# Second mixer's x turned unscaled inside the down product ahead of it, with its root applied where projections leave their banks

**Profile.** How to read it: one execution, slowest core, us unless ns; L and a number is a source line. 1 busy time by engine, 2 the same in 40 slices (tenths; PEclk the granted TensorE clock), 3 DMA queues, 4 the chain that set the end, 5 groups by cost and what they waited for, 6 DMA issues and landing times.

```text
span 1506.2 us, 24185 instructions
## 1 busy us (share of the span) xinstructions
PE 1438.4 (95%) x9464; PEld 1318.7 (88%) x9464; DVE 935.6 (62%) x1342; ACT 745.0 (49%) x1005; POOL 48.6 (3%) x90
## 2 busy tenths in 40 slices
PE   7999978899988999999999999999998999999997
PEld 6899978899987888889998888788887999988886
DVE  4555676655555665668756565666657378766655
ACT  5656553143344544455755444454443438554443
POOL 0000000100000000000020000100000000000000
PEclk9999989999998999999999999999999999999999
DMA  8433420154543545545165555465553410355552
GB/s 314 141 132 125 162 106 28 55 184 176 187 151 128 196 172 202 187 165 180 40 245 182 205 186 179 162 230 198 191 195 140 168 57 2 140 182 193 197 195 84
DMA packets 34053, 239.65 MB, mean 159 GB/s; under 512 B 3962, under 2 KB 4106, under 8 KB 5952
## 3 DMA queue, kind: packets, MB, share of 16 engines
q1 hardware_dynamic: 32544, 232.02, 43.3%
q0 software_dynamic: 1440, 6.67, 1.4%
HBM read 237.07 MB, written 1.08 MB: 158 GB/s over the span
## 4 chain that ended last, share of the span: by engine, by line
PE 78%; DVE 4%; ACT 1%; issue 1%; POOL 0%; POOLq 0%; DVEq 0%; ACTq 0%
PE ps L672 20%; PE ps L643 12%; PE ps L644 12%; PE ps L645 11%; PE ps L675 11%; PE ps L876 2%; PE ps L899 2%; PE ps L1133 1%; PE ps L886 1%; PE ps L585 1%; DVE low L384 1%; ACT high L378 1%; PE ps L2394 1%; PE ps L2386 1%; PE ps L2398 1%
## 5 line engine op out<-in xcount | busy, mean ns | idle before, releaser
L384 DVE TENSOR_TENSOR low<-raw,high 128x2048 fp32r<-128x2048 f32 (+1 forms) x193 | 437.3, 2267 | 241.6 <-ACT high L378 241.2
L378 ACT ACTIVATE high<-raw 128x2048 fp32r<-128x2048 f32 (+1 forms) x193 | 364.1, 1888 | 45.9 <-PE ps L645 40.5
L672 PE MATMUL ps<-nt,high 128*128 128x512 f32 x1344 | 335.8, 392 | 0.0
L672 PEld LDWEIGHTS ps<-nt,high 128*128 128x128 f32 x1344 | 244.2, 189 | 46.3 <-issue 0.9
L643 PE MATMUL ps<-nt,high 128*128 128x256 f32 x696 | 201.0, 289 | 5.7 <-DVE nt L473 4.7
L644 PE MATMUL ps<-nt,high 128*128 128x256 f32 x696 | 199.4, 287 | 0.0
L645 PE MATMUL ps<-nt,low 128*128 128x256 f32 x696 | 199.3, 286 | 0.0
L675 PEld LDWEIGHTS ps<-nt,low 128*128 128x128 f32 x1344 | 183.3, 190 | 13.1
L675 PE MATMUL ps<-nt,low 128*128 128x256 f32 x1344 | 187.4, 282 | 0.0
L643 PEld LDWEIGHTS ps<-nt,high 128*128 128x128 f32 x696 | 136.2, 196 | 6.9 <-DVE low L384 4.3
L644 PEld LDWEIGHTS ps<-nt,high 128*128 128x128 f32 x696 | 136.3, 196 | 0.0
(11 more groups left out here) (370 smaller groups left out, 2281.9 us busy)
## 6 DMA issues: line engine op xcount, KB each, us to landing
raw<-in_stream SPq DMA_DIRECT2D x217, 1024.0 KB, 4.8
late<-in_w POOLq DMA_DIRECT2D x1, 2048.0 KB, 9.0
scr<-bias_by_distance POOLq DMA_DIRECT2D x1, 2048.0 KB, 13.0
scr<-in_mem SPq DMA_DIRECT2D x2, 512.0 KB, 4.8
x<-in_x SPq DMA_DIRECT2D x1, 1024.0 KB, 8.8
out<-xs SPq DMA_DIRECT2D x2, 512.0 KB, 2.6
row<-in_row SPq DMA_DIRECT2D x1, 588.0 KB, 10.5
con<-in_con SPq DMA_DIRECT2D x1, 577.0 KB, 9.7
```

The costliest lines, as they stand in the source:

```text
L378: nc.scalar.activation(high[t % SLOTS][:, 0:n], raw[t % SLOTS][:, 0:n], ACT.Copy).then_inc(w_high, 1)
L384: nc.vector.tensor_tensor(low[t % SLOTS][:, 0:n], raw[t % SLOTS][:, 0:n], high[t % SLOTS][:, 0:n].bitcast(F32), ALU.subtract).then_inc(w_l ...
L672: nc.tensor.matmul(r3(bank, 2), wt[0][:, k, col:col + P], nt[:, :, k, :], start=k == 0, stop=False, skip_group_check=True)
```

**Starting point.**

| | before |
|---|---|
| time, median of 3 runs | 1506.0 us (1505.91 to 1506.61) |
| the profiled execution's own time | 1508.06 us |
| its span in the profile | 1506.2 us |
| PE (matmuls) busy | 1438.4 us, 95% |
| PEld (weight loads) busy | 1318.7 us, 88% |
| DVE (VectorE) busy | 935.6 us, 62% |
| ACT (ScalarE) busy | 745.0 us, 49% |
| POOL (GpSimd) busy | 48.6 us, 3% |
| mean granted TensorE clock | 0.982 |

**Task.**

```python
def _rmsnorm(x, g):
    y = x * lax.rsqrt(jnp.mean(x * x, axis=-1, keepdims=True) + EPS)
    return y * g

for i in range(DEPTH_2):
    h = h + 0.5 * swiglu(rmsnorm(h, ffn_norm_a[i]), ffn_a_w_gate[i], ffn_a_w_up[i], ffn_a_w_down[i])
    m = rmsnorm(h, mix_norm[i])
    if i % N_MIXERS == 0:
        h = h + mla_mixer(m, ...)
    else:
        h = h + nsa_mixer(m, ...)
    h = h + 0.5 * swiglu(rmsnorm(h, ffn_norm_b[i]), ffn_b_w_gate[i], ffn_b_w_up[i], ffn_b_w_down[i])

def nsa_mixer(h, rel_bias, w_in, ...):
    q, k_c, v_c, k_s, v_s, k_w, v_w, g = jnp.split(h @ w_in, cuts, axis=-1)
    gates = jax.nn.sigmoid(g)
    ...
```

**Change tried.** The norm `mx1` joins the late norms: x is turned unscaled inside the last down product of FFN 2, the root is spread over the partitions by two small matmuls after `nkc`, and VectorE and ScalarE multiply by it where they read the projections' banks. The reads of q and of the gate's input go from ScalarE to VectorE; the sigmoid stays on ScalarE. For all FFNs that are followed by a late norm, the second of the two weight splits is put behind the updates of x, the turn of the second token tile's first half comes after quarter 2 instead of with the first token tile's, and ScalarE squares the first token tile between its two groups of turned chunks.

```diff
--- before.py
+++ after.py
@@ -419,7 +419,6 @@
             "yc": (as3(sw["y"], TT), 4, None, yth[:, 2], ytl[:, 2]),
             "ya": (as3(dn["kt"], TT), 4, None, yth[:, 0], ytl[:, 0]),
             "mly": (as3(ml["y"], TT), 8, None) + NTY,
-            "mx1": (xs, 8, "mx1", nth, ntl),
             "nsy": (as3(nl["y"], TT), 8, None) + NTY,
         }
         turn_at, n_ = {}, 0
@@ -494,9 +493,9 @@
             return NORM_OF[name].startswith("ffn")
 
         NORMS = ["mem", "pre", "post", "f0", "mx0", "f1", "f2", "mx1", "f3", "final"]
-        SCALED = ["mem", "pre", "mx1", "final"]
-        LATE = ["f0", "mx0", "f1", "f2", "f3"]
-        SPREAD = ["f0", "f1", "f2", "f3"]
+        SCALED = ["mem", "pre", "final"]
+        LATE = ["f0", "mx0", "f1", "f2", "mx1", "f3"]
+        SPREAD = ["f0", "f1", "f2", "mx1", "f3"]
         norm_src = {"mem": scr[:, 0:TT * D].rearrange("p (t c) -> p t c", t=TT)}
         norm_ss = {n: tiny(TT) for n in NORMS}
         norm_ms = {n: tiny(TT) for n in NORMS}
@@ -510,9 +509,9 @@
                                                                       "norm_scaled"))
 
 
-        def act_norm(act, name):
+        def act_norm(act, name, tiles=range(TT)):
             src = norm_src.get(name, x)
-            for t in range(TT):
+            for t in tiles:
                 if name == "mem":
                     act.wait_ge(mem_here[t], 16)
                 if name == "pre":
@@ -561,7 +560,7 @@
                         last.then_inc(turned, 1)
 
 
-        LATE_GAIN = {"f0": "fa0", "mx0": "mx0", "f1": "fb0", "f2": "fa1", "f3": "fb1"}
+        LATE_GAIN = {"f0": "fa0", "mx0": "mx0", "f1": "fb0", "f2": "fa1", "mx1": "mx1", "f3": "fb1"}
         late_turned, late_high, late_low, late_diag, late_spread, late_root = (
             s_("late_" + n) for n in ("turned", "high", "low", "diag", "spread", "root"))
         diag = scr[:, SCR - 512:SCR - 256].rearrange("p (t c) -> p t c", t=TT)
@@ -1189,8 +1188,9 @@
                 for q, (tt, half) in enumerate(QUARTERS):
                     for j in range(2):
                         if follow and q == 2 and j == 1:
-                            for t2 in range(TT):
-                                pe_late_turn(pe, follow, t2, range(4), t2)
+                            pe_late_turn(pe, follow, 0, range(4), 0)
+                        if follow and q == 3 and j == 0:
+                            pe_late_turn(pe, follow, 1, range(4), 1)
                         if follow and q == 3 and j == 1:
                             pe_late_turn(pe, follow, 0, range(4, KC), 2)
                         last = split_product(ps[2 * tt + half][:, :],
@@ -1283,8 +1283,10 @@
             if tb + 3 * FT + 1 < NT:
                 split_high(act, tb + 3 * FT + 1)
             if follow:
-                act_late_turn(act, follow, range(KC))
-                act_norm(act, follow)
+                act_late_turn(act, follow, range(4))
+                act_norm(act, follow, (0,))
+                act_late_turn(act, follow, range(4, KC))
+                act_norm(act, follow, (1,))
 
         def dve_ffn(dve, f, follow=None):
             tb = TILE[f"f{f}g0"]
@@ -1364,8 +1366,6 @@
             dve.wait_ge(ff_hhigh, ne + 1)
             nc.vector.tensor_tensor(htl_last, r3(ff["h"], 2), hth_last.bitcast(F32), ALU.subtract).then_inc(ff_hlow, 1)
             split_low(dve, te + 4)
-            if tb + 3 * FT + 1 < NT:
-                split_low(dve, tb + 3 * FT + 1)
             update(0)
             update(1)
             if follow:
@@ -1376,6 +1376,8 @@
             update(3)
             if follow:
                 dve_late_turn(dve, follow, range(4, KC))
+            if tb + 3 * FT + 1 < NT:
+                split_low(dve, tb + 3 * FT + 1)
 
 
 
@@ -1481,10 +1483,10 @@
 
 
         (ns_w1, ns_tbl, ns_line, ns_linec, ns_lined, ns_bias, ns_hid, ns_hc, ns_kc, ns_kcd, ns_vc,
-         ns_vcd, ns_cs, ns_cm, ns_ce, ns_posed, ns_ct, ns_ctc, ns_co, ns_cy, ns_zero, ns_pos, ns_pos0, ns_gt) = (
+         ns_vcd, ns_cs, ns_cm, ns_ce, ns_posed, ns_ct, ns_ctc, ns_co, ns_cy, ns_zero, ns_pos, ns_pos0, ns_gt, ns_gate) = (
             s_("ns_" + n) for n in ("w1", "tbl", "line", "linec", "lined", "bias", "hid", "hc", "kc",
                                     "kcd", "vc", "vcd", "cs", "cm", "ce", "posed", "ct", "ctc", "co", "cy", "zero",
-                                    "pos", "pos0", "gt"))
+                                    "pos", "pos0", "gt", "gate"))
         n_gate = tiny(TT * 48)
         n_hid = [tiny(64), tiny(64)]
         n_pos, n_kc = tiny(2), tiny(NSA_G * 2 * NCMP)
@@ -1510,7 +1512,8 @@
             d = dst.rearrange("p (c g two s) -> p g two c s", c=c_dst // 2, g=2, two=2)
             for g in range(2):
                 for half in range(2):
-                    yield d[64 * half:64 * half + 64, g, half], src[64 * g:64 * g + 64]
+                    c = slice(64 * g, 64 * g + 64)
+                    yield d[64 * half:64 * half + 64, g, half], src[c], c
 
 
 
@@ -1614,8 +1617,7 @@
             pool.wait_ge(ns_lined, 16)
             pool.dma_start(nbias, bass.AP(line.tensor, S - P + 1, [[1, P], [2 * S, NSA_H], [1, S]]))\
                 .then_inc(ns_bias, 16)
-            pool_norm(pool, "mx1")
-            pool.wait_ge(turn_low, turn_done("mx1"))
+            pool_late_root(pool, "mx1")
             nc.gpsimd.memset(xs[:, 0, :], 0.0).then_inc(ns_zero, 1)
             pool.wait_ge(ns_hid, 1)
             nc.gpsimd.memset(ns["kw"], 0.0).then_inc(zeroed, 1)
@@ -1808,21 +1810,24 @@
             act_step(act, "uv")
             act_added(act, "f1", [f"mlao{j}" for j in range(4)])
             act_ffn(act, 1, "f2")
-            act_ffn(act, 2)
-            act_norm(act, "mx1")
-            act_turn(act, "mx1")
-
+            act_ffn(act, 2, "mx1")
             act_step(act, "nkc")
+            act_late_root(act, "mx1")
             act_step(act, "nvc")
             for j in range(4):
-                name = f"nq{j}"
-                act_step(act, name)
-                bank_read(name, nc.scalar.activation(ns["q"][:, 512 * j:512 * j + 512], read_bank(act, name)[:, :],
-                                                     ACT.Copy))
+                act_step(act, f"nq{j}")
                 if j == 0:
                     act_step(act, "ng")
-
-                    bank_read("ng", nc.scalar.activation(n_gt, read_bank(act, "ng")[0:48, 0:S], ACT.Sigmoid))
+                    wait_bank(act, "ng")
+                    nc.scalar.activation(n_gt, n_gt, ACT.Sigmoid).then_inc(ns_gate, 1)
+
+            def act_token_values(name, dst):
+                bank = r3(read_bank(act, name), TT)
+                for t in range(TT):
+                    last = nc.scalar.activation(r3(dst, TT)[:, t, :], bank[:, t, :], ACT.Copy,
+                                                scale=norm_rs["mx1"][:, t:t + 1])
+                bank_read(name, last)
+
             act_step(act, "nks")
             act.wait_ge(ns_pos, 1)
             act.wait_ge(ns_hid, 1)
@@ -1830,7 +1835,7 @@
                 nc.scalar.activation(n_hid[m][:, 0:NSA_G * NCMP], ps[1][:, P * m:P * m + NSA_G * NCMP],
                                      ACT.Gelu_apprx_tanh, bias=n_pos[:, m:m + 1]).then_inc(ns_hc, 1)
             act_step(act, "nvs")
-            bank_read("nvs", nc.scalar.activation(ns["vs"], read_bank(act, "nvs")[:, :], ACT.Copy))
+            act_token_values("nvs", ns["vs"])
             act_step(act, "nkw")
             for t in range(TT):
                 act.wait_ge(ns_cm, t + 1)
@@ -1839,7 +1844,7 @@
                     .then_inc(ns_ce, 1)
 
             def act_vw():
-                bank_read("nvw", nc.scalar.activation(ns["vw"], read_bank(act, "nvw")[:, :], ACT.Copy))
+                act_token_values("nvw", ns["vw"])
 
             act_units(act, NSA0, 2 * NSA_H, act_vw, y="nsy")
             act_step(act, "nvw")
@@ -2179,25 +2184,33 @@
 
             add_to_x("f1", [f"mlao{j}" for j in range(4)])
             dve_ffn(dve, 1, "f2")
-            dve_ffn(dve, 2)
-            dve_norm(dve, "mx1")
-            dve_turn(dve, "mx1")
+            dve_ffn(dve, 2, "mx1")
 
             for m, name in enumerate(("nkc", "nvc")):
 
                 dve_step(dve, name)
                 src = r3(read_bank(dve, name), 2)
+                root_row_here(dve, "mx1")
                 dst = xx5[m][:, 0:NSA_G, :].rearrange("p (c two) s -> p two c s", two=2)
                 for g in range(2):
-                    nc.vector.tensor_copy(dst[0:64, g], src[64 * g:64 * g + 64])
-                    ins = nc.vector.tensor_copy(dst[64:128, g, :, 0:S - 1], src[64 * g:64 * g + 64, :, 1:S])
+                    c = slice(64 * g, 64 * g + 64)
+                    nc.vector.tensor_tensor(dst[0:64, g], src[c], root_two[c], ALU.mult)
+                    ins = nc.vector.tensor_tensor(dst[64:128, g, :, 0:S - 1], src[c, :, 1:S], root_two[c, :, 1:S],
+                                                  ALU.mult)
                 bank_read(name, ins)
```

(23 more changed lines are left out.)

**After the run.** Change in run time: -0.26%.

| | before | changed |
|---|---|---|
| median of 20 runs each | 1506.62 us | 1503.12 us |
| span of the profiled execution | 1506.2 us | 1502.0 us |
| PE busy | 1438.4 us | 1435.5 us |
| POOL busy | 48.6 us | 62.6 us |
| mean granted TensorE clock | 0.982 | 0.983 |

The ratio of changed to before is 0.9974, 95% interval 0.9967 to 0.9981: faster by about 3.9 us (0.0026 of 1506.6; the medians themselves lie 3.5 us apart), where 8.3 us were forecast. The time lies 2.6 us above the forecast's range.

What follows compares the result with a forecast made beforehand. TensorE was taken to bound the kernel, so only its idle and slow-clock time around the ends of FFN 0, 1 and 2 could be won. Sum: -4.7 - 4.2 + 0.6 = -8.3 us, so 1497.7 us, between 1495.0 and 1500.5.

Steps and rivals of the forecast that it cites:

- The unscaled turn removes the norm and scaling from the path: FFN 2's end to the second mixer's first projection: entering like the first mixer cuts 21.1 us to 16.4, minus 4.7 us.
- The new root costs TensorE about 0.6 us: At the second mixer: spreading the new root adds about 0.6 us on TensorE, estimated from eight transposes' 1.32 us.
- TensorE's clock stays up: At the second mixer's entrance: the clock stays up as behind the first mixer's same short gaps, first projection at 1.00.
- 1.4 us won at each of three ends by updating x ahead of the second split: Ends of FFN 0, 1 and 2: first wait for x goes, second grows; 1.4 us won at each, 4.2 in all.
- VectorE's added reads of q stay hidden: Second mixer's projections: reads moved to VectorE cost nothing, as it is busy only 2.41 of 6.30 us.

Runs made afterwards that it cites:

- second part of the change alone: The kernel before with only the later second split, the new order of turns and ScalarE's earlier square, second mixer entered as before: 1504.31 us, ratio 0.9980.

**Why the prediction was wrong, and where it was right.**

**The main cause.** The change made the kernel only 3.9 us faster (0.9974, interval 0.9967 to 0.9981) because VectorE's weight splits held the small GpSimd operations that form the second token tile's root. One of 0.18 us took 2.09, one of 0.57 took 2.48. The first projection of the second mixer was then over before the root was there, TensorE stood for 3.42 us, and the next projection ran partly at the lower clock level (mean granted clock 0.77) and took 7.4 us in place of 5.9. Together that is 4.9 us. With one split moved ahead of VectorE's last turned chunks, and nothing else altered, both operations fell back to 0.20 and 0.56 us, the wait vanished, the clock stayed up, and the kernel took 1497.3 us, 9.9 us below the kernel before beside it.

The Trainium skill, "SBUF — State Buffer", section "Who interferes with whom", says that a VectorE instruction with two SBUF inputs contends with a GpSimd instruction that reads SBUF, because its second input comes through a read interface that the two share; it calls the shared pair of ports an exclusive lock, and has the order of issue decide who blocks. By that rule, the traces agree. The split reads `raw` and `high`, both in SBUF. With the moved splits and the new order of turns alone, and the second mixer entered as before, a GpSimd operation begun 0.01 us after a split lasted until 0.06 us after its end: 2.33 us for one that takes 0.2 elsewhere.

**The unscaled turn removes the norm and scaling from the path: right, and about as much as forecast.** The forecast took 4.7 us for making the second mixer's entrance like the first's, and 1.4 us more for the moved split at the end of FFN 2. In the changed kernel the way from VectorE's split to the first projection's first matmul fell from 13.65 to 8.74 us, and the projection, at the full clock, took 6.4 us in place of 7.5: 6.0 us in all against the forecast's 6.1. The entrance without the moved split was measured too: with the second split ahead of the updates at this end and the rest of the change kept, the stretch up to VectorE's read of the second projection was 3.8 us shorter than before, against 4.1 by the forecast (4.7 less 0.6). What the likeness to the first mixer hid is the difference between the two. The first mixer's root was ready at 666.6 us in the changed kernel and first read at 683.0, while the second's is wanted right behind the first projection.

**The new root costs TensorE about 0.6 us: this step failed; with the wait in front of it, it cost 4.1 us, and the clock behind it 1.5.** I priced the two small matmuls (0.71 us in the profile) and not the chain that they wait for: ScalarE's square, then GpSimd's mean, power and diagonal. In the kernel with the split moved ahead of the last turned chunks the chain was free of splits, and was done 0.3 us before TensorE came to it, at 1145.84 against 1146.13 us. There was no room for even one held operation, and the change itself had put the second split right there. I priced that move only by what it frees. At the end of FFN 1 the same move held the same operations just as long (2.09 and 2.48 us) and cost TensorE nothing, as it came to that root 0.3 us after it was ready.

**TensorE's clock stays up: this step failed too, as a consequence.** I expected only short gaps. Behind the 3.42 us gap the clock fell. With 14 more matmuls filling that gap the root came as late as before, but the following projection ran at 1.00, and the stretch was 1.5 us shorter. So TensorE's idling cost 1.5 us on top of the wait itself. The Trainium skill, "TensorE: Matmul & The Clock Gate", section "What's actually happening", has the engine throttled by default, at 1.2 GHz, with activity releasing it to 2.4; by that rule, the trace agrees.

**1.4 us won at each of three ends by updating x ahead of the second split: right in kind, a little small in size.** The forecast let TensorE's first wait for x go and its second grow. The end of FFN 0 gave 1.39 us: the first wait of 1.66 us went, and the second grew from 0.89 to 1.58. FFN 1's end gave 1.88 us, because before, TensorE ran there partly at the lower clock behind the 1.66 us gap (mean granted clock 0.68 over 5.3 us) and afterwards did not (1.00). The forecast had no term for that clock; what it gave back was not foreseen. FFN 2's end gives 1.9 us, as two kernels show that differ only in the split's place at that end (stretches of 21.41 and 23.28 us); in the changed kernel itself the wait for the root swallowed this gain. With this second part of the change alone, and the second mixer entered as before, the kernel took 1504.3 us, beside 1507.2 for the kernel before.

**VectorE's added reads of q stay hidden: right.** Between the read of `nvc` and the end of FFN 3 the lead over the kernel before changed by 0.1 us, and TensorE's four waits in that stretch are the same in both traces (0.8, 0.5, 0.5 and 0.5 us).

**The sum.** The forecast was 8.3 us. Taking out the two items that it lacked, the 3.42 us wait and the 1.5 us of clock, leaves 3.4, against about 3.9 measured. In the kernel with the split moved ahead of the last turned chunks, free of both, the ends of FFN 0 and 1 and the stretch from FFN 2's end to the second projection gave 1.4, 1.9 and 5.6 us by the traces, where 1.4, 1.4 and 5.5 were forecast. That is 8.9 together, and its median lies 9.9 us below the kernel before. The other terms were close, and the chain behind the root was the omission.

**What stays open.** That the hold is one of the shared read interface and not of something else that a split does rests on the Trainium skill's rule named above and on how the two engines' times coincide in the traces; a split with one of its inputs in another memory was not tried. The changed kernel's lead of 0.5 us ahead of the first changed instruction is not explained. In the four other traces this lead is 0.1 to 2.7 us, though the program is the same up to there, so a difference of one or two microseconds between two single executions says little about the change. The stretches compared above do not contain it.

**What to carry to other kernels.**

When a product's scale is applied later, price the chain that makes the scale, not only the instructions that apply it: find when the first reader wants it, and what runs on each engine of that chain at that moment. A GpSimd operation of 0.2 us on the critical path can cost as much as the longest VectorE operation beside it, so place VectorE's SBUF-to-SBUF work where GpSimd's chain is not waiting. An entrance copied from another stage brings its full gain only if what follows it can wait as long for the root.

**What the runs showed of the hardware that was not expected.**

GpSimd's operations of 128x1 elements were held by a VectorE subtraction of two SBUF tensors (0.18 to 2.09 us, 0.57 to 2.48 us), but the same two took 0.20 and 0.56 us where VectorE ran its turned chunks beside the first and about half of the second. An operation of 0.57 us for the first token tile ran wholly beside an update of x, unheld. Turned chunks and updates read one tensor from PSUM and one from SBUF. VectorE itself showed no loss: two splits that ran against GpSimd took 4.49 us together, two without it 4.63.

A gap of 3.42 us on TensorE was followed by a projection at a mean granted clock of 0.77, a price of 1.5 us on top of the wait. In the kernel before, a gap of 1.66 us at the end of FFN 1 was followed by a mean granted clock of 0.68 over 5.3 us, and the same gap at the end of FFN 0 by 1.00: a short gap may or may not cost the clock.
